# Hybrid decoder layer on eight cores: a third gate buffer, the convolution's end between memory steps, the last tile's final norm in two halves

**Trace summary.** One profiled execution on the slowest core, in us unless ns is written; L12 is line 12 of the kernel. 1 busy time (PEld: TensorE's weight loads), 2 busy tenths in 40 slices (PEclk: granted clock), 3 DMA queues, 4 the chain that ended last, 5 costly groups with the idle time before them and its releaser, 6 DMA issues.

```text
span 1660.6 us, 32925 instructions; the slowest of 8 cores (1651.4 to 1660.6 us)
## 1 busy us (share of the span) xinstructions
PE 1593.5 (96%) x10968; PEld 965.7 (58%) x10968; DVE 755.5 (45%) x1815; ACT 936.4 (56%) x1863; POOL 65.0 (4%) x101
## 2 busy tenths in 40 slices
PE   3999799999999999999999999999999999999997
PEld 2466685445666666666665656565565665655443
DVE  4389996612343444344433433343343343343443
ACT  4634134562677777777777767665654654632332
POOL 1011100012000000000000000000000000001000
PEclk9999999999999999999999999999999999999999
DMA  9999953767525252425151606144161451639442
GB/s 248 242 179 208 197 144 61 145 186 181 107 53 102 52 101 60 102 52 114 47 121 34 147 17 150 29 132 95 59 146 38 129 105 55 139 65 199 176 142 87
DMA packets 51855, 192.96 MB, mean 116 GB/s; under 512 B 8048, under 2 KB 12784, under 8 KB 44144
## 3 DMA queue, kind: packets, MB, share of 16 engines
q0 software_dynamic: 13792, 65.54, 25.2%
q1 hardware_dynamic: 33456, 121.12, 23.6%
q10 hardware_dynamic: 4448, 4.19, 0.8%
HBM read 243.79 MB, written 12.58 MB: 154 GB/s over the span
## 4 chain that ended last, share of the span: by engine, by line
PE 78%; DVE 11%; DMA 5%; issue 3%; ACT 2%; DVEq 0%; POOL 0%; ACTq 0%; SPq 0%; POOLq 0%
PE pm L1064 25%; PE pm L1050 24%; DVE acc L806 9%; PE pO L1098 8%; PE pS L1085 7%; PE pm L1116 6%; PE pmm L677 6%; DMA xp<-x_all 2%; DMA wv<-w_out 2%; DMA xb<-x_own 1%; DMA grep<-norm_g_rep 1%; DVE hb L818 1%; ACT P L1176 0%; ACT xp L262 0%; PE pmm L680 0%
## 5 line engine op out<-in xcount | busy, mean ns | idle before, releaser
L1050 PE MATMUL pm<-wv,xT 128*128 128x384 bf16 (+1 forms) x3072 | 515.5, 309 | 0.0
L1064 PE MATMUL pm<-xT,wk 128*128 128x512 bf16 x2048 | 505.9, 379 | 0.0
L1173 ACT ACTIVATE P<-pS,bdg,rstd 128x128 bf16<-128x128 f32 x512 | 233.0, 456 | 289.1 <-PE pS L1085 205.6
L1050 PEld LDWEIGHTS pm<-wv,xT 128*128 128x128 bf16 x3072 | 285.6, 98 | 116.9
L1064 PEld LDWEIGHTS pm<-xT,wk 128*128 128x128 bf16 x2048 | 184.5, 98 | 148.4
L1176 ACT ACTIVATE P<-pS,bnd,rstd 128x384 bf16<-128x384 f32 (+2 forms) x448 | 264.1, 590 | 0.0
L1098 PEld LDWEIGHTS pO<-V,P 128*128 128x128 bf16 x2304 | 189.3, 98 | 122.1 <-issue 7.3
L1098 PE MATMUL pO<-V,P 128*128 128x129 bf16 x2304 | 256.7, 221 | 1.4 <-DVE P L1271 1.0
L1085 PE MATMUL pS<-qT,KT 128*128 128x384 bf16 (+3 forms) x768 | 250.2, 326 | 4.5 <-ACT P L1176 3.6
L1179 ACT ACTIVATE P<-pS,bnd,rstd 128x384 bf16<-128x384 f32 (+2 forms) x256 | 169.9, 671 | 91.1 <-PE pS L1085 81.2
L1210 DVE CAST KT<-pm 128x512 bf16<-128x512 f32 x128 | 88.5, 691 | 234.1 <-PE pm L1064 234.0
(11 more groups left out here) (136 smaller groups left out, 867.6 us busy)
## 6 DMA issues: line engine op xcount, KB each, us to landing
xp<-x_all SPq DMA_DIRECT2D x128, 512.0 KB, 5.3
xT<-x_t POOLq DMA_DIRECT2D x32, 1024.0 KB, 13.1
wb<-w_pack POOLq DMA_DIRECT2D x44, 512.0 KB, 14.9
xp<-w_in SPq DMA_DIRECT2D x32, 512.0 KB, 7.6
xb<-x_own SPq DMA_DIRECT2D x8, 1024.0 KB, 14.0
xo<-x_own SPq DMA_DIRECT2D x8, 1024.0 KB, 6.4
out<-obuf SPq DMA_DIRECT2D x16, 512.0 KB, 2.7
wv<-w_out POOLq DMA_DIRECT2D x8, 512.0 KB, 21.5
```

The source lines that it names most:

```text
L1050: inst = e.matmul(out=pm[gi % 2][:, 0:w], lhsT=x_[:, k, i * 128:(i + 1) * 128], rhs=wv[:, k, c0:c0 + w], start=(k == 0), stop=(k == 15))
L1064: inst = e.matmul(out=pm[gi % 2][:], lhsT=wk[:, k, h * 128:(h + 1) * 128], rhs=x_[:, k, :], start=(k == 0), stop=(k == 15))
L1173: inst = e.activation(out=P[t % NPB][:, 0:128], in_=pS[t % 2][:, 0:128], func=AF.Exp, bias=bdg[c % 2][:, kt, h:h + 1], scale=r_)
```

**Timings so far.**

| what | us |
|---|---|
| median of 4 runs (lowest, highest) | 1662.59 (1662.34, 1664.28) |
| the profiled execution | 1662.47 |
| its span, first to last instruction, on the slowest core (3) | 1660.6 |
| spans of cores 0 to 7 | 1658.9, 1651.4, 1653.2, 1660.6, 1658.9, 1652.0, 1659.5, 1651.7 |
| TensorE (PE) busy | 1593.5, 96% of the span |
| VectorE (DVE), ScalarE (ACT), GpSimd (POOL) busy | 755.5, 936.4, 65.0 |

**Computes.**

```python
h = rmsnorm(x, norm_g)
cv_a, cv_b, cv_gate, fq, fk, fv, f_logit, fox_gate, mq, mem_gate = split(h @ w_in)
u = causal_depthwise_conv(cv_a * sigmoid(cv_b), conv_w, conv_b)      # 31 taps, 512 channels
y_conv = (silu(layernorm(u)) @ w_conv_pw) * silu(cv_gate)
y_fox = fox_attention(fq, fk, fv, log_sigmoid(f_logit + b_f)) * silu(fox_gate)   # 8 heads, causal
mk, mv = split(rmsnorm(mem, mem_norm_g) @ w_mem_kv)
y_mem = softmax(mq mk^T / sqrt(128)) mv * silu(mem_gate)             # 4 heads, 256 memory rows
x = x + concat(y_conv, y_fox, y_mem) @ w_out
return rmsnorm(x, final_g)
```

**Modification.** Three things are changed.

The order of the weight groups: fg 0 stands ahead of mq 0, and mg 0 and mg 1 stand between the last fg groups. `gfs` has three buffers; fg 0 and fg 2 use the first, fg 1 the second, fg 3 the third, which lies where `mean` is written later. VectorE's first MP part waits for the first two buffers' writes, and the additions into `mean`, now a slot LA of their own, wait for the third's.

The order around the memory steps: the long CV slot ends at step 110, and the 14 last steps stand in pairs behind MP 0 to MP 6. LA and LS follow MP 8; lm, lq, SR, RS and U follow later; U stands behind the first four g results, US one result later and with a wait for its own U alone; the 8 transposes ymt stand in pairs ahead of g results 1 to 4; FK begins at r = 12, and four FK stand among the pw results.

The last tile's final norm: each result is multiplied by the final weights right behind the addition of x (into `obuf`), ScalarE squares into another buffer, and then VectorE scales columns 0 to 1023 and ScalarE columns 1024 to 2047, which ScalarE also writes out.

```diff
--- before.py
+++ after.py
@@ -29,8 +29,8 @@
...
 
-WGROUPS = [("b", 0), ("a", 0), ("b", 1), ("a", 1), ("mq", 0), ("mk", 0), ("mq", 1), ("mk", 1), ("fg", 0), ("mv", 0), ("fg", 1), ("mv", 1),
-           ("fg", 2), ("fg", 3), ("mg", 0), ("mg", 1), ("q", 0), ("q", 1), ("q", 2), ("q", 3), ("g", 0), ("g", 1)]
+WGROUPS = [("b", 0), ("a", 0), ("b", 1), ("a", 1), ("fg", 0), ("mq", 0), ("mk", 0), ("mq", 1), ("mk", 1), ("mv", 0), ("fg", 1), ("mv", 1),
+           ("mg", 0), ("fg", 2), ("mg", 1), ("fg", 3), ("q", 0), ("q", 1), ("q", 2), ("q", 3), ("g", 0), ("g", 1)]
 MOVING = ("fg", "mg", "mv")
@@ -289,7 +289,7 @@
...
             hTh = at("hTh_1", [128, 16, 256], BF16, A_V)
-            gfs = [at(f"gfs_{i}", [128, NJ, GW], BF16, A_V + 4096 * i) for i in range(2)]
+            gfs = [at(f"gfs_{i}", [128, NJ, GW], BF16, (A_V, A_V + 4096, A_WK + 28672)[i]) for i in range(3)]
             ymem = at("ymem_1", [128, NJ, 512], BF16, A_V)
@@ -319,7 +319,8 @@
...
             d_wb = [[sem(f"d_wb{i}{h}") for h in range(2)] for i in range(6)]
-            d_gsp = [sem("d_gsp0"), sem("d_gsp1")]
+            d_gsp = [sem("d_gsp0"), sem("d_gsp1"), sem("d_gsp2")]
+            GB = (0, 1, 0, 2)
             d_ycs, d_yms, d_wfst = sem("d_ycs"), sem("d_yms"), sem("d_wfst")
@@ -413,12 +414,12 @@
...
                         fv += 1
-            oslots += [("T", 10), ("T", 11), ("CV", 22, 124)]
+            oslots += [("T", 10), ("T", 11), ("CV", 22, 110)]
             for wi in range(4, 16):
...
                 put_group(wi)
-                behind = {"mq": (0, 1, 2, 3), "fg": (1, 4, 7) if wi == 8 else (2, 5), "mg": (2, 5)}.get(kind, ())
+                behind = {"mq": (0, 1, 2, 3), "fg": (1, 4, 7) if wi == 4 else (2, 5), "mg": (2, 5)}.get(kind, ())
                 tail = oslots[n0:]
@@ -438,32 +439,34 @@
...
                     oslots.append(("MS", r // 2 + 1))
-                if r == 4:
-                    oslots.append(("LS",))
-                if r in (5, 7):
+                if r < 7:
+                    oslots.append(("CV", 110 + 2 * r, 112 + 2 * r))
+                if r == 6:
+                    oslots.append(("RS",))
+                if r == 8:
+                    oslots += [("LA",), ("LS",)]
+                if r in (9, 11):
                     for qc in range(2):
-                        put("lm" if r == 5 else "lq", None, 0, qc)
-                if r in (9, 11):
-                    oslots.append(("SR", (r - 9) // 2))
-                if r == 8:
-                    oslots.append(("RS",))
+                        put("lm" if r == 9 else "lq", None, 0, qc)
+                if r in (13, 14):
+                    oslots.append(("SR", r - 13))
                 if r >= 12:
-                    oslots.append(("U", r - 12))
-                if r >= 10:
                     oslots.append(("FK", fk))
...
             for i in range(8):
-                if i == 1:
-                    for j in range(NJ):
+                if 1 <= i < 5:
+                    for j in (2 * i - 2, 2 * i - 1):
                         put("ymt", None, j, 0)
...
                 if i < 4:
-                    oslots.append(("US", i))
+                    oslots.append(("U", i))
+                if 1 <= i < 5:
+                    oslots.append(("US", i - 1))
             for i in range(8):
                 put("pw", None, i // 2, i % 2)
-                if i in (3, 7):
+                if i % 2 == 1:
                     oslots.append(("FK", fk))
@@ -742,7 +745,7 @@
...
                             e.wait_ge(s_ym, 32)
-                            e.wait_ge(s_lv, 12)
+                        e.wait_ge(s_lv, 6 + 2 * ct)
                         e.activation(out=u2T[:, ct, :], in_=acc[:, ct, :], func=AF.Silu, bias=convp[:, 2, ct:ct + 1],
@@ -768,9 +771,9 @@
...
                         elif kind == "fg":
-                            if gi >= 2 and t == 0:
-                                e.wait_ge(d_gsp[gi % 2], 16)
-                            inst = e.activation(out=gfs[gi % 2][:, t, :], in_=pm_[:, 0:GW], func=AF.Silu)
+                            if gi == 2 and t == 0:
+                                e.wait_ge(d_gsp[0], 16)
+                            inst = e.activation(out=gfs[GB[gi]][:, t, :], in_=pm_[:, 0:GW], func=AF.Silu)
                         elif kind == "mg":
@@ -778,7 +781,7 @@
...
                             e.wait_ge(*ev_of[mi])
-                            e.dma_start(out=gscr[:, :, gi * GW:(gi + 1) * GW].rearrange("j p c -> p j c"), in_=gfs[gi % 2][:]).then_inc(d_gsp[gi % 2], 16)
+                            e.dma_start(out=gscr[:, :, gi * GW:(gi + 1) * GW].rearrange("j p c -> p j c"), in_=gfs[GB[gi]][:]).then_inc(d_gsp[GB[gi]], 16)
                         if kind == "ymt" and t == NJ - 1:
@@ -834,8 +837,8 @@
...
                         if r == 0:
-                            for b in range(2):
-                                e.wait_ge(d_gsp[b], 32)
+                            e.wait_ge(d_gsp[0], 32)
+                            e.wait_ge(d_gsp[1], 16)
                         e.wait_ge(s_mpv, r + 1)
@@ -847,15 +850,16 @@
...
                         e.wait_ge(*ev_of[max(m for m, a in enumerate(accs) if a[:2] == ("a", 1))])
-                        if slot[2] == 124:
+                        if slot[2] >= 110:
                             e.wait_ge(*ev_of[nacc("a") - 1])
                         conv(slot[1], slot[2])
-                        if slot[2] == 124:
-                            for ct in range(1, 4):
-                                e.wait_ge(s_cv, 124)
-                                if ct > 1:
-                                    e.wait_ge(s_ls, ct - 1)
-                                e.tensor_tensor(out=mean[:], in0=acc[:, 0, :] if ct == 1 else mean[:], in1=acc[:, ct, :], op=ALU.add).then_inc(s_ls, 1)
+                    elif slot[0] == "LA":
+                        e.wait_ge(d_gsp[2], 16)
+                        for ct in range(1, 4):
+                            e.wait_ge(s_cv, 124)
+                            if ct > 1:
+                                e.wait_ge(s_ls, ct - 1)
+                            e.tensor_tensor(out=mean[:], in0=acc[:, 0, :] if ct == 1 else mean[:], in1=acc[:, ct, :], op=ALU.add).then_inc(s_ls, 1)
                     elif slot[0] == "RS":
@@ -933,6 +937,7 @@
...
             fg_rep = at("fgrep_1", [128, D], F32, A_WK + 16384)
+            junk = at("junk_1", [128, 4, 512], F32, A_KT)
             sso = [at(f"sso_{i}", [128, 8], F32, A_SM + 2048 + 32 * i) for i in range(2)]
@@ -957,6 +962,7 @@
...
             s_fsq, s_fsum, s_fl, s_frt, s_fn = sem("s_fsq"), sem("s_fsum"), sem("s_fl"), sem("s_frt"), sem("s_fn")
+            s_fx, s_fnA = sem("s_fx"), sem("s_fnA")
             s_mm, s_ev, s_z, s_l, s_zv, s_bias, s_fin, s_fac = (sem("s_mm"), sem("s_ev"), sem("s_z"), sem("s_l"), sem("s_zv"),
@@ -992,7 +998,7 @@
...
                 for j in range(NJ):
-                    for half in range(2):
+                    for half in range(2 if j < NJ - 1 else 1):
                         sl = slice(half * 1024, (half + 1) * 1024)
@@ -1149,7 +1155,7 @@
...
                             e.wait_ge(s_ev, GI[("W", j, ncg)] + 1)
-                            e.activation(out=obuf[j % 2][:, sl], in_=xo[j % 3][:, sl], func=AF.Square,
+                            e.activation(out=obuf[j % 2][:, sl] if j < NJ - 1 else junk[:, ncg, :], in_=xo[j % 3][:, sl], func=AF.Square,
                                          accum_out=sso[j % 2][:, ncg:ncg + 1]).then_inc(s_fsq, 1)
@@ -1158,6 +1164,12 @@
...
                             e.activation(out=s_[:, 6:7], in_=s_[:, 5:6], func=AF.Exp, scale=-0.5).then_inc(s_frt, 1)
+                            if j == NJ - 1:
+                                e.wait_ge(s_fx, 4)
+                                e.wait_ge(s_frt, NJ)
+                                e.activation(out=obuf[j % 2][:, 1024:2048], in_=obuf[j % 2][:, 1024:2048], func=AF.Copy, scale=s_[:, 6:7]).then_inc(s_fnA, 1)
+                                e.wait_ge(s_fnA, 1)
+                                e.dma_start(out=out[j * 128:(j + 1) * 128, 1024:2048], in_=obuf[j % 2][:, 1024:2048]).then_inc(d_out[j % 2], 16)
                         elif slot[0] == "T" and slot[1] < len(TICKS[c]):
@@ -1277,6 +1289,11 @@
...
                             e.tensor_tensor(out=xo[j % 3][:, sl], in0=pm[gi % 2][:], in1=xo[j % 3][:, sl], op=ALU.add).then_inc(s_ev, 1)
+                            if j == NJ - 1:
+                                if ncg == 0:
+                                    e.wait_ge(d_out[j % 2], 32 * (j // 2))
+                                e.wait_ge(s_ev, gi + 1)
+                                e.tensor_tensor(out=obuf[j % 2][:, sl], in0=xo[j % 3][:, sl], in1=fg_rep[:, sl], op=ALU.mult).then_inc(s_fx, 1)
                         elif slot[0] == "FN":
@@ -1285,7 +1302,10 @@
...
                             e.wait_ge(s_frt, j + 1)
-                            for half in range(2):
```

(4 more changed lines are left out.)

**Effect.** Run time went down by 1.1%.

The changed kernel takes 1645.4 us (median of 7 runs) where the kernel before takes 1662.6. The ratio is 0.9891, 95% interval 0.9879 to 0.9903: 18 us faster. The forecast was 21.7 us faster, at 1640.8 us. The profiled execution took 1643.8 us; its spans are 1641.2, 1633.9, 1641.3, 1633.6, 1634.1, 1642.3, 1639.9 and 1633.0 us on cores 0 to 7.

A forecast was written before the change was run, and what follows sets the result against it. TensorE's work was taken to bound the kernel nearly everywhere, with gains only where it waits or runs slow. 13.9 + 3.8 + 5.0 - 0.9 - 0.6 + 0.5 = 21.7 us off 1662.5 gave 1640.8, range 1636.5 to 1646.5.

The forecast's parts named there:

- they meet: First memory step, MP 0: VectorE ready at 248.6 us and TensorE arriving at 248.7, once both come earlier.
- Rival 2: Weight loads around fg2: weights come late in place of the write, returning 13.9 us, 1654.7; chance 0.04 together with rival 4.
- rival 4: Gate group fg2: still waits on fg0's write, so the order fails; counted with Rival 2, chance 0.04 together.
- Convolution between the steps: Memory steps: fourteen convolution steps held back let VectorE keep up; the wait of 2.51 and 1.31 slow clock go, gain 3.8 us.
- rival 3: Memory steps: VectorE sets the pace of all 16, making the kernel slower, about 1702 us; chance 0.02.
- What is late next: After the memory steps: new waits of 0.9 us at the mean's matmul and 0.6 at the first transpose.
- The end: Last tile's scaling and writes: 0.5 us earlier, set by the first half's issue; 1.4 by landing time alone.
- Transposes in pairs: Transposes around the g results: splitting the burst of 32 gains 4.5 us plus 0.5 for slow clock, 5.0 together.
- gate buffers and order: Preparation, gate group fg2: its wait for the write goes, 12.7 us, plus 1.2 for the slow restart, together 13.9.
- The folds: ScalarE's folds into wv: taken as 0, bounded by a gain of 0.7 and a loss of 3 us.
- Nothing is charged: Around the memory steps and wk folds: kept distances and later folds, ending among pw results, cost nothing.
- Rival 1: Preparation and end: late folds, slow clock after new waits and no end gain leave 15.6 us, or 1646.9; chance 0.15.

The follow-up runs named there:

- gate_only: The kernel before with only the new weight-group order and the third gate buffer: no change in time against the kernel before.
- tail_vector: The changed kernel with VectorE scaling both halves of the last tile: equals the changed kernel in time, 7.60 us from last addition to end.
- burst: The changed kernel with the eight transposes in one burst ahead of g result 1 again: mean span 4.9 us longer than with VectorE scaling both last halves.
- mq_first: The changed kernel with mq 0 and fg 0 exchanged in the weight order: 1642.1 us against 1644.1 for the changed kernel beside it.
- steps_only: The kernel before with only the new order around the memory steps: 7.5 us faster than the kernel before by the ratio.
- sq_later: The changed kernel with the second chunk's last two squares behind lc in ScalarE's queue, chunk 0 only: 1.9 us faster than its neighbour.
- combo: The changed kernel with mq 0 ahead of fg 0, additions behind memory step 7, and two squares behind lc: ratio 0.9861 to the kernel before.

**Why the prediction was right, and where it missed.**

**The write wait** went, as forecast: 12.2 us in the mean of the cores. That its gain depends on VectorE coming earlier too, the prediction had in "they meet", and gate_only shows it. Rival 2 and rival 4 fell: no weight came late, no write waited.

**Convolution between the steps** held: VectorE kept up in all 16 steps, and rival 3 fell. The 2.5 us wait and its slow clock went.

**What is late next** named two waits, and both came in at their sizes, 0.9 and 0.6. **The end** was forecast at 0.5 and is 0.4 to 0.45; tail_vector bears out the flow against the 1.4.

**Transposes in pairs** were forecast at 5.0; burst gives 3.8 once mk's copy is taken off, and its waits are half as long as in the kernel before.

**The step that failed** is "gate buffers and order". It counted the moved fg0's matmuls, copies, folds and write, but not what lies ahead of its results in the four PSUM buffers: VectorE's copies of the a results, each behind two convolution steps. Results of 1.75 us in place of 3.45 run into them. That is 3.3 us on every core; it is shown by mq_first, where the waits go. **The folds** were taken at 0, with bounds of +0.7 and -3; the wait on mk's copy grew from 0.2 to 0.7 in the mean and to 2.2 on core 5, so the term was a small loss. **"Nothing is charged"** for the wk folds was wrong too: the order of the steps puts a wait of 1.5 us on `lc` into the first chunk, shown by steps_only, which has it, gate_only, which has not, and sq_later, which removes it. The three make 3.3 + 0.5 + 1.5 = 5.3 us, and 21.7 - 5.3 = 16.4. The other way went TensorE's own pace, slow clock and slow transposes, for which the sum has 3.9 (1.2, 1.3, 0.5 and 0.9): in the mean of the cores the waits ahead of V that went (12.2, 2.7, 2.3 and 1.3) less those that came (3.3, 0.5, 0.9 and 0.6) make 13.2 of V's 18.2, which leaves 5.0. This 5.0 is a remainder and not measured by itself. With these 1.1 the sum is 17.5; measured were 1662.6 - 1644.7 = 17.9.

The profiled executions close in the same way. The mean span fell by 18.4 us, from 1655.8 to 1637.4: V begins 18.2 earlier, `lc` costs 1.5, the end gives 0.45, and the waits on P, the attention's exponentials, were 1.3 shorter (2.5 and 1.0 us before, 1.4 and 0.7 after). No term had these last; the first of the two varies by some 0.5 between executions of the changed kernel.

Two of the signs that were set also missed. The first K matmul was to come about 21 us earlier on every core. It came 18.2 earlier in the mean, and on core 5 14.5, under the 15 that were to show the account wrong. The clock was to be 1.00 from 70 us on, and on core 5 it was not. The other signs held: MP 2 has no wait, and ScalarE waits at most 27 us for the folds, both kinds together.

Rival 1 (part is given back, 1646.9) came nearest in size, by other waits than it named for the most part: a wait on mk's copy was one of three. That the time lies in the stated range owes to the range's reach towards this rival; the forecast itself is missed by 3.9 us.

**What to carry to other kernels.**

When a stage is moved on the engine that sets the time, look at the buffers that the stage before leaves full: a group with shorter results comes round to them sooner, and their copies stand behind other work of another engine. A long wait that ends close ahead of another engine's milestone can be worth nothing until that milestone moves as well, as here the 12.2 us; test the two parts apart and together. And where the last transfers flow without a gap, as here, look at the start of the first one before the end of the last. Small gains show sooner in the span averaged over the cores than in the slowest core's time.

**What was not expected.**

In every profiled execution one core of each pair (0 and 1, 2 and 3, 4 and 5, 6 and 7) has a span 6 to 8 us longer than its neighbour (once, in combo, 12), and which one it is changes from run to run: 0, 3, 4, 6 before; 0, 2, 5, 6 in the changed kernel; 1, 3, 5, 7 in mq_first; 0, 2, 4, 6 in combo. The longer cores wait more for ScalarE's exponentials and for w_out, by 0.8 to 4.8 us (6.9 in that pair of combo). All waits of TensorE together are 1.8 to 6.8 us more (9.0 in that pair); in the changed kernel mk's copy and `lc` are among them, with 0.5 to 2.2 and 0.4 to 2.2. So the waits are much of the difference and do not cover it. The time of the slowest core thus carries a part that no edit here took away, and a gain of 1 or 2 us in the preparation shows clearly in V's beginning and in the mean span, and poorly in the time. The cause stays open.
